# Up projection of a ConvFFN by Strassen's seven products, with two waits moved

**Profile.** One profiled execution on the slowest core, in us unless ns is written; L12 is line 12 of the kernel. 1 busy time (PEld: TensorE's weight loads), 2 busy tenths in 40 slices (PEclk: granted clock), 3 DMA queues, 4 the chain that ended last, 5 costly groups with the idle time before them and its releaser, 6 DMA issues.

```text
span 2789.4 us, 31604 instructions
## 1 busy us (share of the span) xinstructions
PE 2692.7 (97%) x12356; PEld 2087.6 (75%) x12356; DVE 1213.7 (44%) x1282; ACT 746.6 (27%) x840; POOL 194.9 (7%) x197
## 2 busy tenths in 40 slices
PE   4999999999899897999999999999999999999997
PEld 3788888887444444788888888888888888888886
DVE  5534433672543367336533433444334343244345
ACT  3222111222233224223322212232122221132222
POOL 1000000000134145000000000000000000000000
PEclk9999999999999999999999999999999999999999
DMA  9765555783170521422222223222232222322222
GB/s 353 299 236 210 203 204 203 293 307 142 51 151 12 149 77 66 168 90 99 83 95 101 78 93 116 90 90 83 97 106 90 102 84 93 112 90 94 88 93 102
DMA packets 99777, 369.13 MB, mean 132 GB/s; under 512 B 21744, under 2 KB 39200, under 8 KB 69208
## 3 DMA queue, kind: packets, MB, share of 16 engines
q1 hardware_dynamic: 74832, 278.26, 29.3%
q0 software_dynamic: 10880, 72.55, 6.9%
q10 hardware_dynamic: 14000, 17.44, 1.7%
HBM read 346.48 MB, written 21.74 MB: 132 GB/s over the span
## 4 chain that ended last, share of the span: by engine, by line
PE 57%; DVE 1%; DMA 0%; ACT 0%; issue 0%; DVEq 0%; ACTq 0%
PE f_ps L2157 56%; PE f_first_ps L2194 0%; DVE h L2124 0%; PE f_ps L2168 0%; PE f_late_ps L2168 0%; DVE x_lo L2052 0%; DMA h<-in_xT 0%; DVE f_lo L1964 0%; DVE f_square_sum L2004 0%; DMA f_raw<-in_w_out 0%; ACT f_hi L1832 0%; DVE f_full L2046 0%; DVE h L1994 0%; DVE f_square_sum L2000 0%; DVE h L1982 0%
## 5 line engine op out<-in xcount | busy, mean ns | idle before, releaser
L2157 PE MATMUL f_ps<-x_hi,f_hi 128*128 128x512 f32 x1600 | 627.2, 392 | 4.3 <-DVE f_lo L1964 2.5
L2157 PE MATMUL f_ps<-x_hi,f_lo 128*128 128x512 f32 x1600 | 629.6, 393 | 0.0
L2157 PE MATMUL f_ps<-x_lo,f_hi 128*128 128x512 f32 x1600 | 628.2, 393 | 0.0
L1964 DVE TENSOR_TENSOR f_lo<-f_raw,f_hi 128x2048 fp32r<-128x2048 f32 (+1 forms) x164 | 333.3, 2032 | 109.2 <-ACT f_hi L1832 97.0
L1832 ACT ACTIVATE f_hi<-f_raw 128x2048 fp32r<-128x2048 f32 (+1 forms) x164 | 278.6, 1699 | 291.4 <-PE f_ps L2157 285.6
L2157 PEld LDWEIGHTS f_ps<-x_hi,f_hi 128*128 128x128 f32 x1600 | 300.9, 188 | 73.3 <-DVE f_lo L1964 3.3
L2157 PEld LDWEIGHTS f_ps<-x_lo,f_hi 128*128 128x128 f32 x1600 | 300.9, 188 | 69.3
L2157 PEld LDWEIGHTS f_ps<-x_hi,f_lo 128*128 128x128 f32 x1600 | 300.7, 188 | 66.8
L2157 PE MATMUL f_ps<-f_u_hi,f_hi 128*128 128x512 f32 x682 | 267.9, 393 | 0.0
L2157 PE MATMUL f_ps<-f_u_lo,f_hi 128*128 128x512 f32 x682 | 267.4, 392 | 0.0
L2157 PE MATMUL f_ps<-f_u_hi,f_lo 128*128 128x512 f32 x682 | 267.0, 392 | 0.0
(11 more groups left out here) (309 smaller groups left out, 3113.3 us busy)
## 6 DMA issues: line engine op xcount, KB each, us to landing
f_raw<-in_w_up SPq DMA_DIRECT2D x86, 1024.0 KB, 4.8
i_ring<-in_ada_rest POOLq DMA_DIRECT2D x64, 1024.0 KB, 5.3
f_raw<-in_w_down SPq DMA_DIRECT2D x64, 704.0 KB, 4.1
i_raw<-in_w_in SPq DMA_DIRECT2D x38, 1024.0 KB, 4.8
i_ring<-in_ada_first SPq DMA_DIRECT2D x32, 1024.0 KB, 7.4
f_raw<-in_w_out SPq DMA_DIRECT2D x16, 1024.0 KB, 4.8
g_ring<-rrow SPq DMA_DIRECT2D x24, 256.0 KB, 3.6
i_raw<-in_w_first POOLq DMA_DIRECT2D x16, 320.0 KB, 5.1
```

Source lines behind the costliest of these rows:

```text
L1964: nc.vector.tensor_tensor(w_lo[s][:, 0:kt, :], raw[s][:, 0:kt, :], w_hi[s][:, 0:kt, :].bitcast(F32), ALU.subtract).then_inc(lo_ok, 1)
L2157: mm = nc.tensor.matmul(pt[s][:, :], w[s][:, k, :], v[:, c, :], start=(k == 0 and n == 0), stop=(k == len(slots) - 1 and n == 2))
```

**Old kernel.**

- median of 3 runs: 2789.49 us (2786.89 to 2789.79)
- profiled execution: 2791.05 us, of it 2789.4 us from the first to the last instruction
- mean granted TensorE clock: 0.989
- PE busy: 2692.7 us, 97% (12356 products)
- PE's share of the chain that ended last: 57% (engine alone; DVE 1%, DMA 0%, ACT 0%)
- mean of a product with 512 columns in L2157: 392 to 393 ns as a span
- DVE, ACT, POOL busy: 44%, 27%, 7%
- HBM traffic: 346 MB read, 22 MB written; mean 132 GB/s
- tail: first product of the output projection: at 1123.0 us
- up and down projection after the first pair: from about 1335 us

**Task.**

```python
out_lat = jnp.concatenate([mla_lat, ml_lat, na_lat], axis=-1) @ w_out     # 512 tokens, 2048 x 2048

def conv_ffn(hn, w_up, conv_w, conv_b, w_down):
    u = dwconv(hn @ w_up, conv_w, conv_b)      # 2048 -> 2 * 5632, then 3 taps along the tokens
    gate, val = jnp.split(u, 2, axis=-1)
    return (jax.nn.silu(gate) * val) @ w_down  # 5632 -> 2048
```

**Change tried.** The up projection keeps two pairs as they were (`PLAIN`). The other 42 are made in the Winograd form of Strassen's scheme. A pair's weights (16 feature tiles x [gate, val]) are a 2 x 2 array of blocks `a11, a12, a21, a22` of 8 feature tiles each, the normed input one of 2 x 2 (feature halves x token halves). Seven products of 8 x 3 steps with 256 columns (`part`) take the place of 2 x 16 x 3 with 512 columns. For this

- POOL forms four sums of blocks per pair (`block_sums`, 128 x 1024 each), and once, before, four sums of input halves in 32 instructions of 256 columns; these overwrite `h`;
- ACT and DVE split seven blocks of 128 x 1024 (`block_high`, `block_low`) where they split two tiles of 128 x 2048;
- the parts are gathered in two SBUF tiles `c` by four copies on ACT (`part_copy`) and three adds on DVE (`part_add`); the convolution reads `c`;
- `u` goes to HBM (`put_u`) and comes back per group of 11 tiles for the down projection (`get_u`, by POOL's queue), and the residual is stored before the sums overwrite it (16 stores by POOL) and loaded again at the down projection (two loads by SP).

The down groups now follow all up pairs. Two waits move: ACT's Exp and Ln of the gates stand behind the third and the fourth read of the query products, and DVE's wait for x stands behind the second weight tile's low part.

```diff
@@ gates, on ACT
-                act.wait_ge(abs_ok, 1)
-                nc.scalar.activation(E, E, ACT.Exp, scale=-1.0).then_inc(exp_ok, 1)
-                act.wait_ge(onep_ok, 1)
-                nc.scalar.activation(L, U1, ACT.Ln).then_inc(ln_ok, 1)
...
                     if kind != "qr":
                         read(j)
+                    if j == 2:
+                        act.wait_ge(abs_ok, 1)
+                        nc.scalar.activation(E, E, ACT.Exp, scale=-1.0).then_inc(exp_ok, 1)
+                    if j == 3:
+                        act.wait_ge(onep_ok, 1)
+                        nc.scalar.activation(L, U1, ACT.Ln).then_inc(ln_ok, 1)
@@ x at the output projection, on DVE
-                dve.wait_ge(x_ld[0], 16)
                 def out_pair(i):
                     split_lo(dve, 2 * i + 1, 1, KT)
+                    if isinstance(i, int) and i == 0:
+                        dve.wait_ge(x_ld[0], 16)
                     add(dve, 2 * i, 2 * i, 0, 2)
@@ SP: blocks in, u out
+                def load_blocks(i, par):
+                    n = 2 * (i + PLAIN)
+                    for s in range(2):
+                        sp.dma_start(raws[par][s][:, :, :], A["w_up"][bass.ds(n + s, 1), :, :, :]...).then_inc(sl[par], 16)
+                sp.wait_ge(lo_ok, D0)
+                load_blocks(0, 0)
+                put_u(0, 0)
+                sp.wait_ge(tl_ok, 4 * HK)
+                load_blocks(1, 1)
+                put_u(1, 1)
+                def turn(i, par):
+                    sp.wait_ge(bl_ok, split_by(i, 6))
+                    load_blocks(i + 2, par)
+                    put_u(i + PLAIN, par)
...
+                sp.wait_ge(pq_ok, 7 * last + 5)
+                sp.dma_start(h[:, 0:4, :], hd[:, 0:4, :]).then_inc(h_ld[0], 16)
+                load_down(0, 2, 0)
+                sp.dma_start(h[:, 4:KT, :], hd[:, 4:KT, :]).then_inc(h_ld[1], 16)
+                put_u(last + PLAIN, 1)
+                load_down(0, 3, 1)
@@ POOL
+                for m in range(KT):
+                    pool.wait_ge(ev_ok, m + 1)
+                    pool.dma_start(hd[:, m, :], h[:, m, :]).then_inc(h_st[max(0, m - KT + 3)], 16)
...
+                for k in range(HK):
+                    pool.wait_ge(hl, KT + k + 1)
+                    nc.gpsimd.tensor_tensor(h[:, k, LATE], h[:, k, LATE], h[:, k, EARLY], ALU.subtract).then_inc(ts_ok, 1)
+                for k in range(HK):
+                    pool.wait_ge(hl, KT + HK + k + 1)
...
+                    nc.gpsimd.tensor_tensor(h[:, HK + k, LATE], h[:, HK + k, LATE], h[:, k, LATE], ALU.subtract).then_inc(ts_ok, 1)
+                    nc.gpsimd.tensor_tensor(h[:, k, EARLY], h[:, HK + k, LATE], h[:, k, EARLY], ALU.subtract).then_inc(ts_ok, 1)
+                    nc.gpsimd.tensor_tensor(h[:, HK + k, EARLY], h[:, HK + k, EARLY], h[:, HK + k, LATE], ALU.subtract...)
+                def block_sums(i, par, r):
+                    pool.wait_ge(sl[par], 32 * (r + 1))
+                    if positive(i):
+                        pool.wait_ge(bl_ok, split_by(i - 1, 5))
+                    nc.gpsimd.tensor_tensor(s0, a21, a22, ALU.add).then_inc(bs_ok, 1)
+                    pool.wait_ge(bs_ok, 4 * i + 1)
+                    nc.gpsimd.tensor_tensor(s1, s0, a11, ALU.subtract).then_inc(bs_ok, 1)
+                    nc.gpsimd.tensor_tensor(s2, a11, a21, ALU.subtract).then_inc(bs_ok, 1)
+                    pool.wait_ge(bs_ok, 4 * i + 2)
+                    pool.wait_ge(bl_ok, split_by(i, 1))
+                    nc.gpsimd.tensor_tensor(s0, a12, s1, ALU.subtract).then_inc(bs_ok, 1)
+                pool.wait_ge(pq_ok, 7 * last + 2)
+                get_u(0, 0, 4, u_ld[0])
+                pool.wait_ge(pq_ok, 7 * last + 3)
+                get_u(0, 4, 8, u_ld[0])
+                pool.wait_ge(pq_ok, 7 * last + 6)
+                get_u(0, 8, GT, u_ld2)
+                pool.wait_ge(pq_ok, 7 * PAIRS)
+                get_u(1, 0, GT, u_ld[1])
@@ DVE, one pair
+            def block_low(dve, i, q, par):
+                dve.wait_ge(bh_ok, split_by(i, q))
+                nc.vector.tensor_tensor(slot_of(w_lo, q), source(par, q), slot_of(w_hi, q).bitcast(F32), ALU.subtract)...
+            def part_add(dve, i, q, par):
+                dve.wait_ge(pq_ok, 7 * i + q + 1)
+                dve.wait_ge(ra_ok, 4 * i + copied)
+                nc.vector.tensor_tensor(c[to][:, at], bank[par][frm][:, 0:HALF_T], c[to][:, at], ALU.add).then_inc(rd_ok, 1)
+                def opening(i, par):
+                    block_low(dve, i, 4, par)
+                    u_low(dve, i - 1 + PLAIN, 1 - par)
+                    block_low(dve, i, 5, par)
+                    block_low(dve, i, 6, par)
+                def closing(i, par):
+                    part_add(dve, i, 3, par)
+                        block_low(dve, i + 1, 3, 1 - par)
+                    part_add(dve, i, 4, par)
+                        block_low(dve, i + 1, 0, 1 - par)
+                    part_add(dve, i, 5, par)
+                        block_low(dve, i + 1, 1, 1 - par)
+                    block_outer(dve, i, 0)
+                    block_outer(dve, i, 1)
+                        block_low(dve, i + 1, 2, 1 - par)
+                    times(dve, i + PLAIN, (cv_ok, 2 * i + 2))
@@ PE, one part
+            def part(pe, i, q, par):
+                pe.wait_ge(bl_ok, split_by(i, q))
...
+                for k in range(HK):
+                    high, low = form(q, k)
+                    for n, (w, v) in enumerate(((a, high), (a, low), (b, high))):
+                        mm = nc.tensor.matmul(to[:, 0:HALF_T], w[:, k, :], v, start=..., stop=..., skip_group_check=True)
+                mm.then_inc(pq_ok, 1)
```

More of the change, by code:

```diff
@@ L1692, in stage_tail @@
 def stage_tail(nc, A, out, ground, ps, sem, ones, eps, mod, sc_ffn, gfcol, early):
-    UP = 2 * GT
-    PER = UP + KT
-    SLOTS = GT + 1
-    with ExitStack() as ctx:
[L1698 to L1708, removed]
-        x_hi, x_lo, x_raw = early["x_hi"], early["x_lo"], early["x_raw"]
+    PLAIN = 2
@@ new lines, in _ @@
+                for i in range(2):
+                    turn(i, i)
+                with sp.Fori(1, PAIRS // 2 - 1) as r:
+                    for s in range(2):
+                        turn(2 * r + s, s)
+                last = PAIRS - 1
+                sp.wait_ge(bl_ok, split_by(last - 1, 6))
+                for s in range(2):
+                    load_down(0, s, s)
+                put_u(last - 1 + PLAIN, 0)
+                for n in range(3):
+                    sp.wait_ge(h_st[n], 16 if n else 16 * (KT - 2))
@@ new lines, in _ @@
+                sp.wait_ge(bl_ok, 7 * PAIRS)
+                sp.wait_ge(pq_ok, 7 * last + 5)
[4 more added lines that the diff above has]
+                load_down(0, 3, 1)
+                for g in range(GROUPS):
+                    with sp.Fori(2 if g == 0 else 0, KT // 2) as m:
+                        for s in range(2):
+                            load_down(g, 2 * m + s, s)
@@ new lines, in _, with get_u, kept @@
+                turns(pool, block_sums)
+                def get_u(g, a, b, signal):
+                    for j in range(a, b):
+                        pool.dma_start(u_in[g % 2][j][:, :, :], ud[GT * g + j, :, :, :]).then_inc(signal, 16)
+                def kept(tiles):
+                    for n in range(2):
+                        pool.wait_ge(u_st[n], 32 * ((tiles + 1 - n) // 2))
+                last = PAIRS - 1
+                kept(GT)
+                pool.wait_ge(pq_ok, 7 * last + 2)
@@ L1922, in place @@
[L1922 to L1931 removed]
+                middle(act, 0, 0)
@@ L2093, in ups @@
-                def ups(g):
-                    with dve.Fori(1, GT - 1) as j:
-                        pair(g, j, KT)
-                    pair(g, GT - 1, KT if g + 1 < GROUPS else GT)
-                pair(0, 0, KT)
-                ups(0)
+                split_lo_into(dve, F0 + 4, w_lo[1], raw[1], w_hi[1])
+                times(dve, 0, (ev_ok, F0 + 2))
+                for k in range(HK):
+                    form_low(dve, 1, k)
+                u_low(dve, 0, 0)
+                for k in range(HK):
+                    form_low(dve, 2, k)
@@ L2105, in down @@
-                    def down(m, last):
-                        split_lo(dve, t + 2 * m + 1, 1, GT)
+                    t = D0 + KT * g
+                    def down(m):
+                        if not (g == 0 and isinstance(m, int) and m == 0):
+                            split_lo(dve, t + 2 * m + 1, 1, GT)
                         add(dve, t + 2 * m, 2 * m, 0, 5)
```

557 lines of the change are left out of this document (396 added, 161 removed).

**Predicted.** PE, busy 97%, was taken as the bound. Terms -4 - 4 + 10 + 12 - 4 + 15 = +25 on the profiled 2791 us gave 2816, or 2815 against the median; range 2758 to 2858.

**After the run.** Run time went up by 1.2%.

The changed kernel takes 2820.48 us (median of 4 runs, 2818.93 to 2825.36) against 2788.19 of the kernel before beside it: ratio 1.0118, 95% interval 1.0106 to 1.013. It is slower; 2815 was forecast, with 2758 to 2858 as the range. The profiled execution has a span of 2817.3 us, 27.9 more than before.

The account below looks back on a forecast made before the run.

Parts of the forecast that it names:

- Steady pairs: Up loop: POOL and DVE take turns at SBUF, a pair takes 22.0 against 22.09 us; -4 us, ends -80 and +62.
- The adds outside the queue: Steady pair: DVE's three PSUM adds don't take turns with POOL; otherwise 1.26 us a pair, 52 us in all.
- The same rule's first half: DVE instructions with two SBUF inputs contend with POOL instructions reading SBUF; the later is blocked for its full length.
- PE's pace: Steady pair: PE's products alone need 20.13 us, 1.96 us less than before.
- Gates: Query products: PE's 6.22 us wait for ACT's reads goes, partly lost again; -4 us, ends -8 and 0.
- the rotary wait: Query products: the later gates' chain on DVE delays rotary products, so PE waits; only 2.50 us of delay is covered.
- x: Output projection: PE's 2.49 us wait and slow products after it go; -4 us, ends -4.5 and -2.5.
- Input sums: POOL's 32 input subtractions hold DVE's norm and split steps while PE waits; +10 us, ends +5 and +19.
- First Strassen pair: Second pair's blocks load late (8) and the third part waits (4); +12 us, ends 0 and +18.
- the turns: POOL and DVE alternate by whole instructions when both read two SBUF tiles; rival without turns about 2730 us, chance 0.06.
- Closing: Between up and down: u, residual and down weights load together; +15 us, ends +5 and +28.
- the weight behind the residual: Start of down projection: a down weight arrives late behind the residual's load; 6 us of the 15.

Follow-up runs that it names:

- without sums: Changed kernel without POOL's four block sums of a pair, plain blocks taken in their place: 2727.85 us, ratio 0.978.
- fills: Changed kernel with plain blocks for the sums and four POOL fills per pair, which read nothing, waits kept: 2730.55 us, ratio 0.9796.
- a fifth sum: Changed kernel with POOL's second block sum of each pair made twice: 2892.67 us, ratio 1.0371.
- The run with one input: Changed kernel with plain blocks for the sums; POOL's four instructions per pair multiply one block by a scalar: 2736.48 us, ratio 0.9815.
- the run on transitions: Changed kernel with the 32 input subtractions on DVE and the residual's last 3 MB loaded after u: 2810.84 us, ratio 1.009.
- the best version: Changed kernel with pair sums on DVE, residual's last 3 MB after u, second up tile's rounding and low part behind first square sums: 2731.28 us, ratio 0.9794.

**Why the prediction was right, point by point.**

- **Steady pairs**: -4 forecast, 41 x (22.05 - 22.09) = -1.6 measured. The mechanism is shown by the runs without sums, with fills and with a fifth sum: DVE's two-input steps and POOL's two-input sums exclude each other. The run with one input shows its limit. Its parts were a little off both ways: the spans cover 21.1 us instead of 20.6, and 0.9 us stay unused instead of 1.4. That they met at 22.05 is partly luck, since either could have been 0.5 us (20 us in all) different.
- **The adds outside the queue**: shown. All 126 took 409 to 426 ns, against 415 in the earlier trace rows, as the Trainium skill's rule has it ("SBUF — State Buffer", "Who interferes with whom": a DVE instruction with at most one SBUF input, outside its two-port modes, does not contend).

```profile
L2252 DVE TENSOR_TENSOR f_c<-f_ps,f_c x42: 409/411/426, 1381.0 to 2276.2; 128x256 f32<-128x256 f32 x42
```

- **The same rule's first half** holds for the two-input sums here (the loser blocked, 2.66 us for 0.75). That the loser is blocked for the full length does not hold for POOL's one-input instruction, which let DVE go after 0.96 of 2.85 us; there the measurement decides.
- **PE's pace**: 20.13 from the earlier trace rows, 20.09 measured in four runs.
- **Gates**: -4 forecast; from the first query product to the attention's first, 85.0 us before and 83.0 after, -2.0; in the other kernels with this edit it is 83.0 to 84.2. The successor was the rotary wait, as said, and larger than its middle.
- **x**: -4 forecast; the output projection shortened by 6.6. 4.2 of it are the edit, by the run with the two waits alone; the other 2.4 are a different pace of PE in every second tile (last section) and no effect of the edit.
- **Input sums**: +10 forecast, 9.1 in the first pair and 3.0 behind the second, +12.1. Right in place and size, and shown by the run on transitions. What it also showed: the cost is the work at that place as much as the turns, since it moves along when the subtractions do.
- **First Strassen pair**: +12 forecast. The 42 pairs lost 14.3, of which the steady ones are -1.6, and the wait of 3.8 us at the end belongs to the closing: +12.1. The waits at 1373 and 1393 us are the third part and the second pair's blocks: ACT stood idle for 9.34 us until these had landed.
- **Closing**: +15 forecast, 3.8 + 7.1 = 11 measured. The first product and the ninth u tile were late, as said; the weight behind the residual (6) was not. With the slow products behind its waits the first down tile alone lost 9.4 us (17.0 against 7.6), and a faster pace of PE in later tiles (last section) gave 2.3 back.
- **Missed**: the second up tile now comes into the ring of two buffers, so ACT waited for its load, and the square sums, the norm and PE's 3.12 us at 1288 were queued behind: +4.6. With that tile behind the square sums, in the best version, the stage lasts 24.2 us (24.1 before the change). The prediction looked at SP's queue for the late blocks and not at this earlier one. The row of ACT:

```profile
1282.48 1.91 ACT L2085 ACTIVATE f_first_hi<-f_raw 128x2048 fp32r<-128x2048 f32 x1 [5.22 <-DMA f_raw<-in_w_up]
```

Sum of these: -2.0 - 6.6 + 4.6 + 12.1 + 12.1 - 1.6 + 10.9 = +29.5, and -1.7 in the rest of the front, 27.8 of 27.9 us. That the total came within 3 us of the +25 is luck too: the missed +4.6 stands against the pace of PE (-2.4 and -2.3) that nobody forecast, and the -1.7 is within the front's differences between runs.

**What to carry to other kernels.**

Before work is given to POOL to relieve DVE, add up what both read from SBUF with two inputs: if POOL's instruction is twice as long, the sum can be longer than with DVE alone, and an idle engine is no free one. The profile shows it in advance where the two have met once, as a step with ten times its usual span. And a saving in products counts only from the point where every engine's list fits under the new, shorter pace; the one-off costs of the new buffers (loads that wait for a shared place, sums between a chain's steps, everything back at once at the end) were here 40 us, where the two moved waits gave 6.
